# Score operands of a hybrid decoder layer: stacked halves against whole upper and low tiles

## What was changed

K and q each get one whole tile of upper parts and one of low parts. A K piece is copied out with one copy and one subtraction of 128 partitions, q with one of each. A score takes three matmuls over 64 partitions, hi by hi, hi by lo and lo by hi, instead of two over 128.

```diff
-        q_hl = q_flat[:, :].rearrange("p (s n) -> p s n", s=4)
+        q_hl = q_flat[:, 0:2 * HEADS * P].rearrange("p (s n) -> p s n", s=2)
-        k_st = [k_flat[:, 0:SCOLS], k_flat[:, SCOLS:2 * SCOLS]]
+        k_hi, k_lo = k_flat[:, 0:SCOLS], k_flat[:, SCOLS:2 * SCOLS]
...
-                    eng.mul(q_hl[0:QK, 0, :], t_ps[0][0:QK, :], QK ** -0.5)
-                    eng.mul(q_hl[QK:P, 1, :], t_ps[0][QK:P, :], QK ** -0.5).then_inc(q_hi_ok, 1)
-                    eng.wait_ge(q_hi_ok, 1)
-                    eng.copy(q_hl[QK:P, 0, :], q_hl[0:QK, 0, :].bitcast(F32))
-                    eng.copy(q_hl[0:QK, 1, :], q_hl[QK:P, 1, :].bitcast(F32)).then_inc(q_ok, 1)
+                    eng.mul(q_hl[:, 0, :], t_ps[0], QK ** -0.5).then_inc(q_hi_ok, 1)
...
-                        eng.copy(k_st[0][0:QK, ca:cb], src[0:QK, 0:cb - ca])
-                        eng.copy(k_st[1][QK:P, ca:cb], src[QK:P, 0:cb - ca]).then_inc(k_hi_ok, 1)
+                        eng.copy(k_hi[:, ca:cb], src[:, 0:cb - ca]).then_inc(k_hi_ok, 1)
...
-                    eng.memset(q_hl[QK:P, 2, :].bitcast(F32), 0.0)
-                    eng.memset(q_hl[0:QK, 3, :].bitcast(F32), 0.0)
...
-                    eng.scalar_tensor_tensor(q_hl[0:QK, 2, :], t_ps[0][0:QK, :], QK ** -0.5, q_hl[0:QK, 0, :].bitcast(F32), ALU.mult, ALU.subtract)
-                    eng.scalar_tensor_tensor(q_hl[QK:P, 3, :], t_ps[0][QK:P, :], QK ** -0.5, q_hl[QK:P, 1, :].bitcast(F32),
+                    eng.scalar_tensor_tensor(q_hl[:, 1, :], t_ps[0], QK ** -0.5, q_hl[:, 0, :].bitcast(F32),
                                              ALU.mult, ALU.subtract).then_inc(freed["t0"], 1)
...
-                        eng.tensor_tensor(k_st[0][QK:P, ca:cb], src[0:QK, 0:cb - ca], k_st[0][0:QK, ca:cb].bitcast(F32), ALU.subtract)
-                        eng.tensor_tensor(k_st[1][0:QK, ca:cb], src[QK:P, 0:cb - ca], k_st[1][QK:P, ca:cb].bitcast(F32), ALU.subtract).then_inc(free, 1)
+                        eng.tensor_tensor(k_lo[:, ca:cb], src[:, 0:cb - ca], k_hi[:, ca:cb].bitcast(F32), ALU.subtract).then_inc(free, 1)
...
-                        eng.wait_ge(q_ok, 1)
...
-                    qs = slice(h * P, (h + 1) * P)
+                    qs, rows = slice(h * P, (h + 1) * P), slice(m * QK, (m + 1) * QK)
...
-                        eng.matmul(to, q_hl[:, m, qs], k_st[m][:, at:end], start=True, stop=False)
-                        ins = eng.matmul(to, q_hl[:, 2 + m, qs], k_st[m][:, at:end], start=False, stop=True)
+                        eng.matmul(to, q_hl[rows, 0, qs], k_hi[rows, at:end], start=True, stop=False)
+                        eng.matmul(to, q_hl[rows, 0, qs], k_lo[rows, at:end], start=False, stop=False)
+                        ins = eng.matmul(to, q_hl[rows, 1, qs], k_hi[rows, at:end], start=False, stop=True)
```

More of the change, by code:

```diff
@@ L556, in build @@
         dt_e, adt_ok, weight_e, weight_ok = (sem(n) for n in ("dt_e", "adt_ok", "weight_e", "weight_ok"))
-        q_hi_ok, q_ok = sem("q_hi_ok"), sem("q_ok")
+        q_hi_ok = sem("q_hi_ok")
         k_hi_ok = sem("k_hi_ok")
@@ L1001, in _ @@
                     eng.tensor_copy(strict_r[:, :], cbm[:, :]).then_inc(strict_ok, 1)
-                    eng.memset(q_hl[QK:P, 2, :].bitcast(F32), 0.0)
-                    eng.memset(q_hl[0:QK, 3, :].bitcast(F32), 0.0)
-                    eng.memset(k_st[0][:, L:SCOLS].bitcast(F32), 0.0)
-                    own(eng, eng.memset(k_st[1][:, L:SCOLS].bitcast(F32), 0.0))
+                    eng.memset(k_hi[:, L:SCOLS].bitcast(F32), 0.0)
+                    own(eng, eng.memset(k_lo[:, L:SCOLS].bitcast(F32), 0.0))
                     eng.wait_ge(params_in, 48)
```

## The program it belongs to

```python
q = pad_front(q.reshape(b, l, ATTN_HEADS, 2, ATTN_QK_DIM))
k = pad_front(k.reshape(b, l, ATTN_HEADS, 2, ATTN_QK_DIM))
...
s = jnp.einsum('bqhmd,bkhmd->bhmqk', qi, k).astype(jnp.float32) * scale
p = jax.nn.softmax(jnp.where(mask, s, MASK_VALUE), axis=-1)
a = p[:, :, 0] - lam * p[:, :, 1]
```

## The kernel as it stood

| | |
|---|---|
| time, median of 3 runs | 403.33 us (403.07 to 403.38) |
| the profiled execution: its time, its span | 402.98 us, 401.3 us |
| granted TensorE clock, mean of each core | 0.994 to 0.996 |
| busy: TensorE, its weight loads, DVE, ACT | 391.5, 376.1, 287.2, 200.3 us |

### One profiled run, no edit

The page is one execution under the profiler, slowest core; times in us unless marked ns, Lnnn a source line. Parts: engine busy times, 40 slices in busy tenths (PEclk is TensorE's granted clock), DMA queues, the critical chain, the costliest instruction groups (busy, mean ns, idle before and its releaser), DMA issues.

```text
span 401.3 us, 6756 instructions; the slowest of 8 cores (401.0 to 401.3 us)
## 1 busy us (share of the span) xinstructions
PE 391.5 (98%) x2652; PEld 376.1 (94%) x2652; DVE 287.2 (72%) x514; ACT 200.3 (50%) x361; POOL 14.1 (4%) x40
## 2 busy tenths in 40 slices
PE   8999999999999999999999999999999999999992
PEld 6999999999999999999999999999999999998772
DVE  3867523697868939688668966588666986889793
ACT  3766421673636245643565534373435644562762
POOL 3121000000000000001000000000000000000010
PEclk9999999999999999999999999999999999999998
DMA  7942570471333506361110502013110423558951
GB/s 211 312 174 60 139 171 2 153 206 55 112 106 106 158 2 166 117 189 54 52 46 10 157 2 83 23 39 133 39 54 1 132 79 106 144 147 245 291 117 53
DMA packets 12595, 44.63 MB, mean 111 GB/s; under 512 B 1666, under 2 KB 1667, under 8 KB 12564
## 3 DMA queue, kind: packets, MB, share of 16 engines
q1 hardware_dynamic: 12564, 44.21, 36.9%
HBM read 43.68 MB, written 0.52 MB: 110 GB/s over the span
## 4 chain that ended last, share of the span: by engine, by line
PE 90%; DVE 4%; issue 3%; ACT 1%; POOL 0%; POOLq 0%; ACTq 0%; DVEq 0%
PE ps L1372 15%; PE ps L1374 15%; PE ps L1373 15%; PE ps L1318 6%; PE ps L1446 4%; PE ps L1445 4%; PE ps L1444 4%; PE ps L1527 3%; PE ps L1386 3%; PE ps L1479 2%; PE ps L1435 2%; PE ps L1430 2%; PE ps L1438 2%; PE ps L1308 1%; PE ps L1385 1%
## 5 line engine op out<-in xcount | busy, mean ns | idle before, releaser
L1372 PE MATMUL ps<-u_hl,t_hi 128*128 128x346 f32 (+1 forms) x384 | 125.3, 326 | 0.1
L1374 PE MATMUL ps<-u_hl,t_lo 128*128 128x346 f32 (+1 forms) x384 | 123.5, 322 | 0.0
L1373 PE MATMUL ps<-u_hl,t_hi 128*128 128x346 f32 (+1 forms) x384 | 123.2, 321 | 0.0
L1372 PEld LDWEIGHTS ps<-u_hl,t_hi 128*128 128x128 f32 x384 | 72.2, 188 | 0.8 <-issue 0.3
L1373 PEld LDWEIGHTS ps<-u_hl,t_hi 128*128 128x128 f32 x384 | 72.2, 188 | 0.3
L1374 PEld LDWEIGHTS ps<-u_hl,t_lo 128*128 128x128 f32 x384 | 72.2, 188 | 0.0
L1187 DVE SCALAR_TENSOR_TENSOR region<-region,par 128x346 f32<-128x346 f32 (+1 forms) x108 | 62.3, 577 | 6.7 <-ACT region L889 4.1
L969 DVE TENSOR_TENSOR n_lo<-raw_w,n_hi 128x1024 fp32r<-128x1024 f32 (+1 forms) x45 | 54.1, 1223 | 8.4 <-ACT n_hi L751 8.2
L839 ACT COPY region<-ps 128x346 f32<-128x346 f32 (+1 forms) x36 | 16.2, 449 | 70.1 <-PE ps L1374 70.1
L751 ACT CAST n_hi<-raw_w 128x1024 fp32r<-128x1024 f32 (+1 forms) x45 | 46.2, 1050 | 0.1
L1446 PE MATMUL ps<-n_hi,u_hl 128*128 128x256 f32 (+1 forms) x152 | 43.4, 286 | 0.0
(11 more groups left out here) (257 smaller groups left out, 605.5 us busy)
## 6 DMA issues: line engine op xcount, KB each, us to landing
raw_w<-w_chunks SPq DMA_DIRECT2D x54, 512.0 KB, 4.5
region<-seq SPq DMA_DIRECT2D x8, 512.0 KB, 10.1
region<-in_w_out SPq DMA_DIRECT2D x8, 512.0 KB, 6.3
raw_w<-in_w_out SPq DMA_DIRECT2D x8, 512.0 KB, 5.7
raw_w<-w_wide SPq DMA_DIRECT2D x2, 544.0 KB, 14.1
gates<-seq SPq DMA_DIRECT2D x1, 512.0 KB, 9.2
convs<-in_final_norm_w SPq DMA_DIRECT2D x1, 512.0 KB, 9.7
out<-convs SPq DMA_DIRECT2D x2, 256.0 KB, 2.5
```

The source lines that it names most:

```text
L1372: eng.matmul(dst[:, 0:cb - ca], hi, u_hi[:, k, ca:cb], start=k == 0, stop=False)
L1373: eng.matmul(dst[:, 0:cb - ca], hi, u_lo[:, k, ca:cb], start=False, stop=False)
L1374: ins = eng.matmul(dst[:, 0:cb - ca], lo, u_hi[:, k, ca:cb], start=False, stop=k == KD - 1)
```

## On the chip

| | before | after |
|---|---|---|
| time, median (lowest to highest) | 403.36 us (403.07 to 404.13, 4 executions) | 409.19 us (407.22 to 410.97, 4 executions) |
| profiled execution: time, span of the slowest core | 402.98 us, 401.3 us | 407.69 us, 405.9 us |
| busy: TensorE, DVE, ACT | 391.5, 287.2, 200.3 us | 397.6, 278.7, 193.6 us |

The account below looks back on a forecast made before the run. The prediction took the kernel as bound by TensorE where the change acts. It summed 403.33 + 3.84 - 0.9 = 406.3 us, with a little for row-count changes 406.4 us, within 404.9 to 407.8 us.

Parts of the forecast that it names:

- main term: In the eight score steps, 24 added matmuls of 348 columns at 0.16 us each: 3.84 us more.
- The rival: In score steps, 64-row matmuls at half pace: 0.72 instead of 0.96 us per step, kernel about 400.5 us; faster given 0.07.
- The step that failed first: Changes between 128-row and 64-row use of the array: a little added, taking 406.3 to 406.4 us.
- What comes back: TensorE waits for ACT and DVE work, before the first score matmul and at 96.00 us: 0.5 to 0.9 us back.
- The second wait: At 96.00 us TensorE waits 0.43 us for a DVE convolution addition behind the mask step; half to all counted back.

## Review

### Why the prediction was wrong, and where it was right

**The direction and its main term were right.** The forecast was that TensorE is saturated and that 24 more matmuls, at the 0.16 us by which their starts follow each other, cost 3.84 us, since half the contraction rows save nothing. With one of the three products of each score left out again, six matmuls of 64 rows per step instead of nine, core 0 was 3.7 us shorter. The weight load took 185 ns over 64 rows against 188 over 128. The Trainium skill states this for the weight load in TensorE: Matmul & The Clock Gate, section "LDWEIGHTS (loading the stationary operand)": its time goes by columns and not by contraction rows. The trace agrees.

**The rival, that 64-row matmuls run at half the pace, did not come.** Inside a score step they start 0.16 us apart, as those of 128 rows do.

**The step that failed first: the change between 128 and 64 rows was put at about 0.1 us in all, because "no row prices" it.** It costs 2.7 us. Where a matmul with another row count follows (a border), the distance ahead of it is 0.09 us longer and the one behind it 0.10 us, and the change made 14 such borders. With the same nine matmuls all over 128 rows, q padded with zeros, the usual core went from 405.4 to between 402.2 and 402.9 us, the lowest time on one chip from 407.86 to 404.62 us, and the longer distances that the change had brought vanished. In the traces the weight load behind a border starts together with its matmul instead of 0.12 to 0.16 us ahead of it, and comes ahead again when the row count stays. The price did stand in the trace of before: its matmuls of 16 rows were followed by a score matmul whose successor came 0.27 us after it instead of 0.16. The Trainium skill states in TensorEngine Tiling (Array Packing), section "Key Properties", that changing the tiling mode drains TensorE. If a change between 128 and 64 rows is such a change of mode, which no run here settles, the traces agree that it costs: 0.19 us each.

**What comes back was under-sized.** The forecast gave back 0.5 to 0.9 us in two waits of TensorE, one for the last subtraction of K ahead of the first scores, one for an addition of the convolution units; by its own terms, all of 0.47 us and half to all of 0.43 us, the lower end should have been 0.7. The two waits gave 1.4 us from start to start, as the restart behind a wait costs too, and 1.1 us in the kernel with the new copies and six matmuls of 128 rows per step. The second wait was also read a little wrong: the addition did not queue behind the mask step on VectorE, which was idle for 1.45 us ahead of it, but waited for a ScalarE copy, which stood behind the exponential of the scores that the mask step released. Starting that step about 1.0 us earlier still moved the whole chain. A further 0.3 us at 177 us and some 0.5 to 0.7 us behind the last matmul were not forecast. With TensorE's matmuls as before, K's copies shortened and q's two extra copies gone, the cores fell from between 401.0 and 401.3 us to between 399.4 and 399.9 us. Why the part behind the last matmul is shorter, 6.9 us against 7.4 in the mean of the cores, is not settled: VectorE waits 0.08 instead of 0.42 us between two operations on one column there, in each profile of a kernel with the new copies.

**These parts make the fixed loss 4.1 us,** where 3.1 us were forecast: 3.8 for matmuls, 2.7 for borders, less 1.7 in waits and 0.7 at the end. An estimate from them is 403.3 + 4.1 = 407.4 us, near the upper end of the range of 404.9 to 407.8 us, and two of the four executions were at 407.22 and 407.69 us. So the borders used up nearly all the room that the range left: of six later executions of the changed kernel the four without a long core took 407.86 to 408.29 us, just outside, and ten with the late operation of the next paragraph left out had a median of 407.99 us.

**The rest of the way to the median of 409.19 us is single long cores, which no term of the forecast held.** In two of four executions the longest core took 408.9 or 409.2 us instead of 405.4. Those two were not profiled, so their cause is taken over from others of the same length. In another set two profiled cores of the changed kernel, at 407.6 and 408.9 us, show it: one GpSimd operation on a single column near the end, the power for the last group's normalisation, took 4.87 us instead of 1.46, TensorE waited 2.0 us for it, and on the longer core its granted clock was then 0.57 in the 4 us from 396 us on, 1.6 us more. It does not need the change. The kernel before had executions of 405.5 to 407.5 us in both later sets, and the nine matmuls over 128 rows had a core with the same late operation. With that operation left out, 22 executions of the two kernels held none so long, and the kernels stood at 403.61 and 407.99 us, 4.4 us apart. So the 5.8 us between the first medians are about 4.1 to 4.4 us of the change, and the rest is most likely that operation, late in two of four executions after and in none of four before. Without the borders' 2.6 us beyond the forecast the median would have been about 406.6 us, an estimate, and inside the range even with the long cores. Whether the change makes it late more often isn't settled (four of ten executions after were at 410.68 us or more; of before, twelve of 44 in the later sets were at 405.48 us or more).

**The main cause:** on a saturated TensorE the change adds 24 matmuls (3.8 us) and 14 changes of the row count (2.7 us). What it saves on ScalarE and VectorE, 6.7 and 8.5 us of busy time, gives back only 2.4 us: what TensorE had waited for, and a shorter end.

### What to carry to other kernels

On a saturated TensorE, count matmuls by columns and count the places where the row count changes: in this kernel one cost more than a 348-column matmul (0.19 against 0.16 us), so a short 64-row step between 128-row streams pays two of them; padding with zeros to 128 rows was free in matmul time. Price a change of operand shape from any place in the trace where the shape already changes, and read the distance of starts on both sides of it, and whether the weight load still runs ahead of its matmul. Before a median of a few executions is put down to a change, look at the spans of the cores: a single long core among even ones points to something else.

### What the runs showed that was not expected

A GpSimd operation on 128x1 values took 0.55 us in most places, 1.46 us at one place on every core, and there sometimes 4.87 us. Why it is late isn't known. Having been idle for 36 us isn't enough: with this operation left out, the last one came after more than 47 us and took 0.55.
